# HGRN2 level loop: one crossed product for both directions becomes one half-width product per direction

**Profile.** The page is one execution under the profiler, slowest core; times in us unless marked ns, Lnnn a source line. Parts: engine busy times, 40 slices in busy tenths (PEclk is TensorE's granted clock), DMA queues, the critical chain, the costliest instruction groups (busy, mean ns, idle before and its releaser), DMA issues.

```text
span 2489.8 us, 34502 instructions
## 1 busy us (share of the span) xinstructions
PE 2328.0 (94%) x12970; PEld 2149.1 (86%) x12970; DVE 1176.7 (47%) x1702; ACT 1017.8 (41%) x1526; POOL 1430.1 (57%) x604
## 2 busy tenths in 40 slices
PE   5999998999989989999999999999998999999997
PEld 2899998878877888999988999897888778989997
DVE  4344316664563366554234443274647436655422
ACT  5433336333544443522254333454343445352322
POOL 4677655546455665555547776554543656555552
PEclk8999999999999999999999999999999999999998
DMA  6444433324333333333325543333332433333332
GB/s 246 159 159 164 144 127 120 118 102 136 117 117 131 136 127 127 119 127 124 123 100 177 169 161 132 123 127 106 105 112 84 153 119 110 110 136 127 124 117 72
DMA packets 95587, 322.83 MB, mean 130 GB/s; under 512 B 11104, under 2 KB 17504, under 8 KB 95200
## 3 DMA queue, kind: packets, MB, share of 16 engines
q1 hardware_dynamic: 88128, 312.02, 37.2%
q10 hardware_dynamic: 7328, 8.97, 1.1%
HBM read 316.75 MB, written 4.20 MB: 129 GB/s over the span
## 4 chain that ended last, share of the span: by engine, by line
PE 57%; issue 17%; POOL 14%; DVE 6%; ACT 3%; DMA 2%; SPq 0%; POOLq 0%; ACTq 0%; DVEq 0%
PE ps L658 15%; POOL wlo L625 14%; PE ps L659 14%; PE ps L660 14%; PE ps L667 2%; PE ps L807 1%; PE ps L808 1%; PE ps L809 1%; PE ps L858 1%; PE ps L1092 1%; PE ps L1094 1%; PE ps L1093 1%; ACT whi L1168 1%; DMA raw<-in_w_mod 1%; ACT x L1243 1%
## 5 line engine op out<-in xcount | busy, mean ns | idle before, releaser
L625 POOL TENSOR_TENSOR wlo<-raw,whi 128x1024 fp32r<-128x1024 f32 (+2 forms) x600 | 1429.9, 2397 | 1021.1 <-ACT whi L1168 994.3
L1168 ACT CAST whi<-raw 128x1024 fp32r<-128x1024 f32 (+1 forms) x600 | 617.1, 1038 | 861.4 <-DMA raw<-in_w_f 441.0
L658 PE MATMUL ps<-h_hi,whi 128*128 128x384 f32 x2176 | 745.6, 343 | 13.6 <-POOL wlo L625 8.7
L660 PE MATMUL ps<-h_hi,wlo 128*128 128x384 f32 x2176 | 734.4, 338 | 0.0
L659 PE MATMUL ps<-h_lo,whi 128*128 128x384 f32 x2176 | 733.6, 337 | 0.0
L658 PEld LDWEIGHTS ps<-h_hi,whi 128*128 128x128 f32 x2176 | 413.8, 190 | 31.9 <-issue 12.3
L659 PEld LDWEIGHTS ps<-h_lo,whi 128*128 128x128 f32 x2176 | 413.4, 190 | 5.6 <-issue 1.0
L660 PEld LDWEIGHTS ps<-h_hi,wlo 128*128 128x128 f32 x2176 | 412.9, 190 | 0.0
L658 PE MATMUL ps<-act_hi,whi 128*128 128x384 f32 x704 | 241.6, 343 | 3.1 <-DVE vb L1730 3.1
L660 PE MATMUL ps<-act_hi,wlo 128*128 128x384 f32 x704 | 240.9, 342 | 0.0
L659 PE MATMUL ps<-act_lo,whi 128*128 128x384 f32 x704 | 240.8, 342 | 0.0
(11 more groups left out here) (292 smaller groups left out, 2811.3 us busy)
## 6 DMA issues: line engine op xcount, KB each, us to landing
raw<-in_w_f SPq DMA_DIRECT2D x232, 512.0 KB, 3.7
raw<-in_w_in SPq DMA_DIRECT2D x216, 512.0 KB, 3.7
raw<-in_w_down SPq DMA_DIRECT2D x64, 512.0 KB, 3.6
raw<-in_w_down SPq DMA_DIRECT2D x32, 384.0 KB, 3.0
raw<-in_w_branch SPq DMA_DIRECT2D x24, 512.0 KB, 3.7
raw<-in_w_mod SPq DMA_DIRECT2D x16, 512.0 KB, 5.2
raw<-in_w_out SPq DMA_DIRECT2D x16, 512.0 KB, 3.7
x<-in_x ACTq DMA_DIRECT2D x1, 1536.0 KB, 6.6
```

What stands on the lines that cost most here:

```text
L625: nc.gpsimd.tensor_tensor(wlo[s][:, 0:w], raw[s][:, 0:w], whi[s][:, 0:w].bitcast(F32), ALU.subtract).then_inc(w_split, 1)
L658: mm(out, hi_, xh[:, xc, :], start=start and n == 0, stop=False)
L660: last = mm(out, lo_, xh[:, xc, :], start=False, stop=stop and n == len(chunks) - 1)
L1168: act.copy(whi[s][:, 0:w], raw[s][:, 0:w]).then_inc(w_hi, 1)
```

**Old kernel.**

| what | value |
|---|---|
| median of 3 runs | 2491.74 us (2488.42 to 2498.81) |
| the profiled execution's own time | 2491.74 us |
| its span in the trace | 2489.8 us |
| TensorE matmul (PE) busy | 2328.0 us, 94% |
| VectorE (DVE) busy | 1176.7 us, 47% |
| ScalarE (ACT) busy | 1017.8 us, 41% |
| GpSimd (POOL) busy | 1430.1 us, 57% |
| mean granted TensorE clock | 0.973 |

**Task.**

```python
q = jax.nn.silu(hq).reshape(bsz, seq, HG_HEADS, HG_DK)          # 4 heads of 128
logf = jnp.logaddexp(jnp.log(lb), jnp.log1p(-lb) + jax.nn.log_sigmoid(fpre))
kk = (1.0 - lb) * jax.nn.sigmoid(-fpre)                         # keys, one set per direction
o_hg, hg_new = _bidir(_hgrn2_scan, (q, kk[:, :, 0], iv, logf[:, :, 0]),
                      (q, kk[:, :, 1], iv, logf[:, :, 1]), (hg_s,))
```

**Modification.** Each level is now two rounds, one for each direction d. A round multiplies the keys of that direction, used in place from `kk` (a whole 128-token tile as the stationary operand), with only the 64 asking columns of the tile, so the product is 128x128x64. Rounds alternate between banks 6, 7 and banks 4, 5, and a round waits only for the updates of the round before the last. ScalarE's copy into `y_hg` and its two semaphores are gone, and so are the crossed access patterns; VectorE's instructions handle one direction each. The fill that stood ahead of the first level is gone, and the filler is dealt out in 15 equal slots and three smaller ones in place of 10, 8, seven of 19 and three of 8.

```diff
-SLOTS = {"hg": (10, 8) + (19,) * 7 + (8,) * 3, ...
+SLOTS = {"hg": (10,) * 15 + (8,) * 3, ...
...
 LEVELS = (1, 2, 4, 8, 16, 32, 64)
+HG_LEVELS = tuple((h, d) for h in LEVELS for d in range(2))
...
# TensorE
-                fill(l, "hg", 1)
-                for j, h in enumerate(LEVELS):
-                    pe.wait_ge(hg_a, j + 1 + passed(hg_a))
-                    pe.wait_ge(hg_u, 2 + j + passed(hg_u))
-                    pe.wait_ge(hg_c, 3 + j + passed(hg_c))
+                for j, (h, d) in enumerate(HG_LEVELS):
+                    pe.wait_ge(hg_u, max(j + 1, 2) + passed(hg_u))
+                    pe.wait_ge(hg_c, max(3, j + 2) + passed(hg_c))
                     for t in range(NT):
                         for g in range(NH):
-                            last = mm(ps[4 + t][:, g * P:(g + 1) * P], y_hg[:, g, cols(t)], asks_of(qa, g, t, h),
-                                      start=True, stop=True)
+                            n = t * NH + g
+                            bank = (6, 4)[j % 2] + n // 8
+                            asks = qa[:, d, g, cols(t)].rearrange("p (b two h) -> p b two h", two=2, h=h)
+                            last = mm(ps[bank][:, n % 8 * 64:n % 8 * 64 + 64], kk[:, d, g, cols(t)],
+                                      asks[:, :, 1 - d, :], start=True, stop=True)
                     last.then_inc(hg_m, 1)
-                    fill(l, "hg", 2 + j)
+                    fill(l, "hg", 1 + j)
...
# ScalarE
             def hgrn(l):
                 for slot in range(len(SLOTS["hg"])):
-                    j = slot - 1
-                    if slot:
-                        late_out(l, "hg", slot - 1)
-                    if 0 <= j < len(LEVELS):
-                        h = LEVELS[j]
-                        if j:
-                            act.wait_ge(hg_x, j + passed(hg_x))
-                        else:
-                            act.wait_ge(post, 8 + passed(post))
-                            act.wait_ge(hg_m, NT + passed(hg_m))
-                        act.copy(y_hg[:, :, :].rearrange("p g t -> p (g t)").rearrange(
-                            "p (b two h) -> p two b h", two=2, h=h), all_keys(kk, h)).then_inc(hg_a, 1)
-                    fill_out(l, "hg", slot, held=False)
+                    fill_out(l, "hg", slot)
...
# VectorE
-                for j, h in enumerate(LEVELS):
+                for j, (h, d) in enumerate(HG_LEVELS):
                     dve.wait_ge(hg_m, 3 + j + 1 + passed(hg_m))
-                    step.done()
-                    k_, f_ = all_keys(kk, h), behind_keys(fd, h)
-                    tt(k_, k_, f_, ALU.mult).then_inc(hg_x, 1)
-                    q_, f_ = all_asks(qa, h), before_asks(fd, h)
-                    tt(q_, q_, f_, ALU.mult).then_inc(hg_u, 1)
+                    if d == 0:
+                        step.done()
+                    qh, kh, fh = (halves(flat(a, d), h) for a in (qa, kk, fd))
+                    nb = NH * T // (2 * h)
+                    whole = lambda two: fh[:, :, two, 0:1].to_broadcast([P, nb, h])
+                    tt(qh[:, :, 1 - d, :], qh[:, :, 1 - d, :], whole(d), ALU.mult)
+                    tt(kh[:, :, d, :], kh[:, :, d, :], whole(1 - d), ALU.mult).then_inc(hg_u, 1)
...
-                    for d in range(2):
-                        last = nc.vector.copy_predicated(
-                            dst[:, :, :, 1 - d, :], hmask[:, d, j:j + 1, :].to_broadcast([P, NT * NH, 64]).rearrange(
-                                "p n (b h) -> p n b h", h=h), got[:, :, d, :, :])
-                    last.then_inc(hg_c, 1)
-                    dve.wait_ge(hg_x, j + 1 + passed(hg_x))
-                    dve.wait_ge(hg_u, 2 + j + 1 + passed(hg_u))
-                    both = halves(fd[:, :, :, :].rearrange("p d g t -> p (d g t)"), h)
-                    step(tt(both[:, :, 0, 0:1], both[:, :, 0, 0:1], both[:, :, 1, 0:1], ALU.mult))
+                    nc.vector.copy_predicated(
+                        dst, hmask[:, d, lev:lev + 1, :].to_broadcast([P, NT * NH, 64]).rearrange(
+                            "p n (b h) -> p n b h", h=h),
+                        got.rearrange("p (n b h) -> p n b h", n=NT * NH, h=h)).then_inc(hg_c, 1)
+                    if d == 1:
+                        dve.wait_ge(hg_u, 2 + j + 1 + passed(hg_u))
+                        both = halves(fd[:, :, :, :].rearrange("p d g t -> p (d g t)"), h)
+                        step(tt(both[:, :, 0, 0:1], both[:, :, 0, 0:1], both[:, :, 1, 0:1], ALU.mult))
```

More of the change, by code:

```diff
@@ L116 @@
 SEQ = [sequence(l) for l in range(L)]
-SLOTS = {"hg": (10, 8) + (19,) * 7 + (8,) * 3, "n0": (40, 72, 10, 6), "ml": (1,) * 8, "nm": (4, 1, 1), "si": (1,) * 6,
+SLOTS = {"hg": (10,) * 15 + (8,) * 3, "n0": (40, 72, 10, 6), "ml": (1,) * 8, "nm": (4, 1, 1), "si": (1,) * 6,
          "sp": (1,) * 16, "n2": (6, 1, 1)}
@@ L146 @@
 TOTAL = {"br_a": 3, "br_hi": 8, "br_y": 3, "br_z": 12, "cv_t": 6, "act_done": 44,
-         "gate_t": 44, "gated": 44, "hg_a": 7, "hg_c": 10, "hg_i": 1, "hg_k": 4, "hg_m": 10, "hg_p": 4, "hg_s": 4, "hg_t": 4,
-         "hg_u": 9, "hg_x": 7, "ln_acc": 6, "ln_bc": 6, "ln_mean": 3, "ln_out": 24, "ln_rs": 3, "ln_s": 21, "ln_sq": 24, "ln_std": 3,
+         "gate_t": 44, "gated": 44, "hg_c": 17, "hg_i": 1, "hg_k": 4, "hg_m": 17, "hg_p": 4, "hg_s": 4, "hg_t": 4,
+         "hg_u": 16, "ln_acc": 6, "ln_bc": 6, "ln_mean": 3, "ln_out": 24, "ln_rs": 3, "ln_s": 21, "ln_sq": 24, "ln_std": 3,
          "ln_var": 3, "ln_x": 3,
@@ L155 @@
 LEVELS = (1, 2, 4, 8, 16, 32, 64)
+HG_LEVELS = tuple((h, d) for h in LEVELS for d in range(2))
 HG_STATES = ((0, 1), (1, 2), (0, 0), (1, 0))
-assert len(SLOTS["hg"]) == len(LEVELS) + 5
+assert len(SLOTS["hg"]) == len(HG_LEVELS) + 4
 def build(nc, ins, outs):
@@ L274, in build @@
         assert e8 <= mz0 + 6144 and max(e3, e4, e7) <= 229376
[L276 to L301, removed]
         def gate(b, n=1):
@@ L362, in build @@
         hg_u = signal("dve", "hg_u")
-        hg_x = signal("dve", "hg_x")
-        hg_a = signal("act", "hg_a")
         hg_m = signal("pe", "hg_m")
@@ L886, in inter @@
                     return last
-                pe.wait_ge(hg_u, 2 + len(LEVELS) + passed(hg_u))
-                pe.wait_ge(hg_c, 3 + len(LEVELS) + passed(hg_c))
+                pe.wait_ge(hg_u, 2 + len(HG_LEVELS) + passed(hg_u))
+                pe.wait_ge(hg_c, 3 + len(HG_LEVELS) + passed(hg_c))
                 clear("hg", 2, 3)
@@ L1305, in conv_out, with fill_out @@
                 af(bank[:, 0:T], cbuf[b % 2][:, :], ACT.Tanh).then_inc(cv_t, 1)
-            def fill_out(l, phase, slot, led=(), held=True):
-                if slot and held:
+            def fill_out(l, phase, slot, led=()):
+                if slot:
                     late_out(l, phase, slot - 1)
@@ L1887, in hgrn @@
             def hgrn():
+                flat = lambda a, d: a[:, d, :, :].rearrange("p g t -> p (g t)")
                 halves = lambda a, h: a.rearrange("p (b two h) -> p b two h", two=2, h=h)
@@ L1893, in hgrn @@
                        ident[:, :].unsqueeze(1).to_broadcast([P, NH, P]), ALU.mult).then_inc(hg_c, 1)
-                for j, h in enumerate(LEVELS):
+                for j, (h, d) in enumerate(HG_LEVELS):
                     dve.wait_ge(hg_m, 3 + j + 1 + passed(hg_m))
-                    step.done()
-                    k_, f_ = all_keys(kk, h), behind_keys(fd, h)
-                    tt(k_, k_, f_, ALU.mult).then_inc(hg_x, 1)
-                    q_, f_ = all_asks(qa, h), before_asks(fd, h)
-                    tt(q_, q_, f_, ALU.mult).then_inc(hg_u, 1)
+                    if d == 0:
[5 more added lines that the diff above has]
+                    tt(kh[:, :, d, :], kh[:, :, d, :], whole(1 - d), ALU.mult).then_inc(hg_u, 1)
+                    lev = LEVELS.index(h)
+                    first = (6, 4)[j % 2]
+                    dst = att[:, :, :, :].rearrange("p t g s -> p (t g) s").rearrange(
+                        "p n (b two h) -> p n b two h", two=2, h=h)[:, :, :, 1 - d, :]
+                    got = banks8[:, first:first + 2, :].rearrange("p a b -> p (a b)")[:, 0:NT * NH * 64]
```

**Outcome.** New time over old: 1.0091, so slower.

| | before | after |
|---|---|---|
| median of 8 runs | 2486.56 us (2475.68 to 2498.81) | 2509.15 us (2496.59 to 2517.63) |
| ratio, 95% interval | | 1.0091 [1.0063, 1.0118] |
| span of the profiled execution | 2489.8 us | 2502.2 us |
| TensorE busy in it | 2328.0 us | 2350.6 us |

The kernel became slower by 0.9%, 22.6 us. The two profiled executions are only 12.4 us apart, since single executions of one kernel scatter by some 20 us, most of it along with the granted clock. So stages are compared in the traces, and kernels by their medians.

What follows compares the result with a forecast made beforehand. The prediction took TensorE to set the pace in the level loops and summed 2491.7 + 37 (products) - 5 (saved waits) + 2 (new waiting) - 3 (split weights) to about 2523 us, range 2510 to 2537.

Steps and rivals of the forecast that it cites:

- The step on the products: Level loops on TensorE: record spacing is per instruction, so twelve more products a level add 35 to 39 us.
- the size of what comes back: TensorE's waits in the level loops: 5 us saved and 3 us recovered, against 2 us of new waiting.
- saved waits: Products' waits on ScalarE's key copies (1.7 us) and most of 4.6 us on masked copies go: 5 us less.
- recovery on split weights: TensorE's wait for split weights (2.8 us at L807): GpSimd gains time during the extra products, 3 us back.
- new waiting: First round of each layer, with no filler ahead of it, may wait 1 us a layer: 2 us more.
- one of these waits (2.8 us): TensorE's wait for split weights at L807, from which the forecast put 3 us back.
- a base that was too high: The kernel before, taken as 2491.7 us, to which the forecast added its terms.
- The direction: Whole kernel: slower by over 0.5%, chance 0.91; faster by over 0.5% had 0.03.
- Vector work: VectorE in the level loops: work nearly the same, in smaller pieces, and still hidden behind TensorE.

**Why the kernel became slower, and where the prediction missed.**

**Main cause.** The change makes 24 products per level where there were 12, each with half the columns, and a product with 64 columns costs TensorE what one with 128 costs. A group of twelve takes 2.59 us at either width, 112 ns between records. Over the 14 levels of both layers the groups sum to 38.3 us before and 73.3 us after (starts of the records, to the next instruction's), and TensorE sets the pace there: it is idle for only 16.5 us of the 231.8 us of the level loops and what stands right behind them before, and for 5.9 of 252.8 us after. This was shown on the chip both ways. The kernel before with its products cut to 64 columns (half of each left out) took 0.9999 of its time [0.9974, 1.0025]; with twelve products more a level it took 30 us more (1.0121 [1.0079, 1.0162]). The kernel after with only twelve of its 24 products a level fell back to 0.9994 of the kernel before [0.9971, 1.0018].

**Why half the columns don't halve a product.** The other 128 columns count: those of the stationary operand, whole tiles of keys. With 64 columns of keys and 64 of queries the record distance fell to 58 ns and the kernel to 0.9954 of before; with 64 of keys and 128 of queries it was 109 ns, with 128 and 64 it was 112, and records with 128 stationary columns and only 2 moving ones also start 111 to 112 ns apart. The Trainium skill, "TensorE: Matmul & The Clock Gate", section "LDWEIGHTS (loading the stationary operand)", has the load's time go by the operand's columns, at P / 1.2 ns, from which I estimate 107 ns for 128 and 53 for 64. The traces agree within 5 ns, with 112 and 58. The same page's section "Back-to-back issue gap" has about 81 ns a matmul for a stream of load and matmul pairs with 128 columns; here, in fp32, 112 ns were measured, and the measurement decides.

**The step on the products had the right size, by a looser reason.** The prediction held that spacing is set per instruction and not per column, and put 12 more products a level at 35 to 39 us. The groups grew by 73.3 - 38.3 = 35.0 us; one group of the profiled execution of before, at a mean granted clock of 0.63, took 4.08 us in place of 2.6, and without that it would be some 36. The prediction took 115 and 103 ns from merged groups, where both widths have 112, and it said "per instruction". That is not so: with 64 stationary and 64 moving columns the same instruction has 58 ns. The 112 ns are the load of 128 stationary columns.

**The step that failed is the size of what comes back.** The prediction set 5 us of saved waits on ScalarE's copies and on the masked copies, and 3 us of recovery on split weights, against 2 us of new waiting: 6 us net. TensorE's idle time in the level loops and the states behind them fell by 10.6 us, from 16.5 to 5.9. By waits: those of the products on ScalarE's copy and on VectorE fell from 6.3 to 1.7 us, 4.6 where 3 net had been forecast; those on split weights from 5.5 to 0.8 us and on the row behind the modulation from 1.1 to nothing, where 3 us had been forecast. That second part needs nothing of the new order. The kernel before with doubled products also lost 7.0 us of idle time, 4.6 of it on split weights (5.5 to 0.9 us), as GpSimd's subtractions and ScalarE's copies go on while TensorE works longer. The forecast saw one of these waits (2.8 us) and not the other 2.7 us of its kind.

**The sum stood on a base that was too high.** It began with 2491.7 us, the median of three runs; over eight runs before has 2486.6 us, 5 us less. By the traces the sum is 2486.6 + 36 - 10.6 = 2512 us, against 2509.15 measured, inside the interval of the ratio (15.7 to 29.3 us more than before). The forecast of 2523 us was 14 too high: 5 from the base, 5 from the returns, 1 from the products, and 3 that these runs don't resolve. The measured time lies 1 us below the lower bound of 2510; with either of the two 5 us terms set right, and the range moved along, it would have lain inside. The direction came as forecast.

**Vector work did not stay the same.** The prediction called it nearly unchanged, in smaller pieces, and hidden. Hidden it was, unchanged it was not. In the first layer's levels the multiplications of keys and queries took 31.8 us before (7 of each, 1536 elements a partition) and 49.0 us after (14 of each, 768); in the second layer 26.9 and 42.2. Timelines after, VectorE and then GpSimd:

```profile
519.27 3.16 DVE L1863 TENSOR_TENSOR qa<-qa,fd 128x768 f32<-128x768 f32 x1 [5.45 <-PE ps L831]
522.35 3.15 DVE L1864 TENSOR_TENSOR kk<-kk,fd 128x768 f32<-128x768 f32 x1
...
535.42 0.96 DVE L1863 TENSOR_TENSOR qa<-qa,fd 128x768 f32<-128x768 f32 x1
...
541.10 0.94 DVE L1864 TENSOR_TENSOR kk<-kk,fd 128x768 f32<-128x768 f32 x1
...
1741.59 0.95 DVE L1864 TENSOR_TENSOR kk<-kk,fd 128x768 f32<-128x768 f32 x1
```

```profile
519.22 11.60 POOL L597 TENSOR_TENSOR wlo<-raw,whi 128x1024 fp32r<-128x1024 f32 x4 [13.90 <-ACT whi L1141]
...
535.45 3.17 POOL L597 TENSOR_TENSOR wlo<-raw,whi 128x1024 fp32r<-128x1024 f32 x1 [1.57 <-ACT whi L1141]
```

The instruction of 522.35 us takes 3.15 us while GpSimd subtracts; its like takes 0.94 us at 541.10, and the same round of the second layer 0.95 us at 1741.59, both with GpSimd idle. Of the 56 multiplications after, the 26 that find a subtraction under way each end 0.81 to 0.82 us behind it, and the other 30 take 0.94 to 0.98 us. It goes the other way too: the VectorE instruction of 535.42 us started first and took 0.96 us, and the subtraction of 535.45 us took 3.17 us where 2.4 is the median. The Trainium skill, "SBUF — State Buffer", section "SBUF: two separate sides", describes an exclusive lock between a VectorE operation with two SBUF inputs and a GpSimd one that reads SBUF, held for a whole instruction by whichever starts first; the trace agrees, with the 0.82 us behind the subtraction and the 3.17 us just told.

By itself the work hardly grew: 14 instructions at 1.75 us are 24.5 us a layer, 28 at 0.95 are 26.6. The rest of the growth is time held up. Over both layers 8 of 28 instructions met a subtraction before and 26 of 56 after. How often they meet depends on when they fall as well as on their number, and no run parts the two: the kernel before with doubled products, which keeps the 28 long ones, had only 2 of them held up and spent 28.9 and 24.6 us on them. With 24 products a level the growth stayed hidden from TensorE. With twelve in the same structure it showed, as waits of 3.2 us behind the last level and 1.6 us on the masked copies, 4.8 of the 6 us by which that kernel's idle time exceeds that of the kernel with 24. So it gained less on the kernel before than the saved waits had promised.

**The clock has no visible part in the measured difference.** The mean granted clock over the runs is 0.974 for both kernels. A straight line through the spans of all executions against their clock, with one offset a kernel, gives the change +23.3 us (within 2.3, at 95%), the doubled products +28.7 (3.0), the two-round structure with twelve products -4.7 (2.3) and the half columns -1.8 (2.4). By this fit the structure is worth some 5 us and its doubled products cost 28. The fit is worked out from the runs' records and spans more than one chip, and it takes the differences in clock between kernels for chance (0.972 in the mean for twelve products in two rounds); the plain ratios agree but can't resolve the 5 us. In the traces TensorE's idle time in and right behind the level loops is 4.5 us less in that kernel than in the one before.

**What to carry to other kernels.**

Before a matmul is split into narrower ones, look at the distance of the records at both widths: with a 128-column stationary operand, 64 moving columns took as long as 128 here in fp32, and only narrowing both sides to 64 shortened the product. Where an engine that sets the pace gets more work, list all its waits in that stretch: those on engines that run on meanwhile come back by themselves, here 7 us against some 37 us of added products. And where VectorE's instructions with two inputs in SBUF share their time with GpSimd's, count them before splitting them: each one was held up for as long as the subtraction under way still ran, up to 2.4 us here.

**What the runs showed of the hardware.**

Load and stream of an fp32 product overlap: 128 and 128 columns give 112 ns a record, 128 of keys and 64 of queries 112, 64 and 128 give 109, 64 and 64 give 58. Not expected was that a VectorE multiplication of 768 elements goes from 0.94 to 3.15 us beside GpSimd's subtractions, which it waits out to the end. With twice as many instructions of half the size the work of a layer took 17 and 15 us longer; how much of that is due to their number and how much to when they fell isn't shown.
